# Latent attention: query blocks in alternating order, and the context products one slot later

**Trace summary.** How to read it: one execution, slowest core, us unless ns; L and a number is a source line. 1 busy time by engine, 2 the same in 40 slices (tenths; PEclk the granted TensorE clock), 3 DMA queues, 4 the chain that set the end, 5 groups by cost and what they waited for, 6 DMA issues and landing times.

```text
span 2826.6 us, 42358 instructions
## 1 busy us (share of the span) xinstructions
PE 2685.5 (95%) x15781; PEld 1357.9 (48%) x16048; DVE 1899.6 (67%) x2637; ACT 1090.0 (39%) x1665; POOL 1674.9 (59%) x916
## 2 busy tenths in 40 slices
PE   7999888999999999999899999888999999999998
PEld 4666554454444444444444444455554444444443
DVE  6888778575666674256999999777747656664043
ACT  3566566243333200014554343677743433331000
POOL 4777656336677679845348777711113566675884
PEclk9999999999999999999999999999999999999999
DMA  4122455631111153332213222598873111113332
GB/s 150 50 64 72 95 117 120 192 119 54 60 54 55 63 179 127 105 132 82 53 38 149 104 82 97 126 193 193 193 216 130 68 60 60 60 54 126 127 105 97
DMA packets 312622, 297.98 MB, mean 105 GB/s; under 512 B 252720, under 2 KB 252848, under 8 KB 312480
## 3 DMA queue, kind: packets, MB, share of 16 engines
q1 hardware_dynamic: 300672, 272.05, 33.6%
q10 hardware_dynamic: 11808, 23.99, 2.6%
HBM read 189.51 MB, written 35.70 MB: 80 GB/s over the span
## 4 chain that ended last, share of the span: by engine, by line
PE 78%; DVE 6%; issue 4%; DMA 4%; ACT 3%; POOL 2%; ACTq 1%; DVEq 0%; POOLq 0%; SPq 0%
PE ps L1684 23%; PE ps L327 20%; PE ps L309 14%; PE ps L2501 4%; DMA pt<-split 4%; PE ps L643 4%; PE ps L392 4%; PE ps L913 2%; PE ps L2012 2%; PE ps L649 1%; PE ps L2056 1%; DVE split L841 1%; PE ps L884 1%; PE ps L2518 1%; DVE prob L1028 1%
## 5 line engine op out<-in xcount | busy, mean ns | idle before, releaser
L266 POOL TENSOR_TENSOR w_hi<-w_stage,ones 128x1024 bf16<-128x1024 f32 (+1 forms) x115 | 237.6, 2066 | 139.7 <-PE ps L327 85.3
L269 POOL TENSOR_TENSOR w_lo<-w_stage,w_hi 128x1024 bf16<-128x1024 f32 (+1 forms) x115 | 266.5, 2317 | 9.0
L1501 DVE SCALAR_TENSOR_TENSOR x_res<-x_res,ps 128x1024 f32<-128x1024 f32 x32 | 39.0, 1218 | 319.6 <-PE ps L327 318.8
L327 PE MATMUL ps<-w_hi,hid_hi 128*128 128x512 bf16 x689 | 206.3, 379 | 1.6 <-POOL w_lo L269 0.8
L327 PE MATMUL ps<-w_hi,hid_lo 128*128 128x512 bf16 x690 | 206.5, 379 | 0.7
L327 PE MATMUL ps<-w_lo,hid_hi 128*128 128x512 bf16 x690 | 206.5, 379 | 0.7
L2501 PE MATMUL ps<-lat_hi,q_now 128*128 128x512 bf16 (+3 forms) x737 | 186.3, 325 | 5.5 <-DVE row_max L2566 5.5
L309 PE MATMUL ps<-xt_hi,w_hi 128*128 128x512 bf16 x598 | 178.8, 379 | 3.1 <-DVE score L2171 2.5
L309 PE MATMUL ps<-xt_hi,w_lo 128*128 128x512 bf16 x596 | 178.3, 379 | 0.6
L309 PE MATMUL ps<-xt_lo,w_hi 128*128 128x512 bf16 x592 | 177.6, 379 | 0.8
L1684 PE MATMUL ps<-xt_lo,w_hi 128*128 128x512 bf16 x426 | 161.6, 379 | 0.5
(11 more groups left out here) (305 smaller groups left out, 7513.8 us busy)
## 6 DMA issues: line engine op xcount, KB each, us to landing
w_stage<-in_l_up SPq DMA_DIRECT2D x88, 512.0 KB, 3.8
w_stage<-in_l_down SPq DMA_DIRECT2D x88, 512.0 KB, 3.7
w_stage<-in_l_o SPq DMA_DIRECT2D x32, 512.0 KB, 5.9
w_stage<-in_l_q SPq DMA_DIRECT2D x32, 512.0 KB, 5.4
q_split<-q_out SPq DMA_DIRECT2D x32, 512.0 KB, 2.6
q_now<-q_split SPq DMA_DIRECT2D x16, 1024.0 KB, 5.4
w_stage<-in_l_qkv SPq DMA_DIRECT2D x24, 512.0 KB, 4.1
x_spilled<-x_res ACTq DMA_DIRECT2D x16, 512.0 KB, 2.6
```

Of the source, the lines that this page charges most:

```text
L266: pool.tensor_tensor(hi, w_stage[slot][:, 0:cols], ones[:, 0:1].to_broadcast([P, cols]), ALU.mult).then_inc(w_cast[slot], 1)
L269: pool.tensor_tensor(lo, w_stage[slot][:, 0:cols], hi, ALU.subtract).then_inc(w_split[slot], 1)
L327: mm = pe.matmul(ps[:, bank + h, :], a[:, k, rows], w[:, h * HALF:(h + 1) * HALF], start=(k == first and m == 0), stop=(k == tiles - 1 and ...
```

**Old kernel.**

| what | value |
|---|---|
| time, median of 3 runs (lowest to highest) | 2830.73 us (2829.38 to 2832.75) |
| the profiled execution's time, and its span | 2828.45 us, 2826.6 us |
| TensorE busy over the span | 2685.5 us, 95% |
| scores of the latent attention (L2501), first and last start | 1793.3 to 2080.3 us |
| context products (L2518), first and last start | 1807.6 to 2091.2 us |
| stretch 1904 to 1941 us: TensorE, VectorE, ScalarE busy | 33.00, 29.26, 26.53 of 37.00 us |
| the same stretch: granted clock, DMA share | 1.00, 0.90 |
| DMA turns of the weights (L2606) | 128, median 3.9 us to landing |

**Task.**

```python
logits = jnp.einsum('bqhd,bqkd->bqhk', qb.astype(F32), k_sel) * scale
p = jax.nn.softmax(jnp.where(valid[:, :, None, :], logits, -jnp.inf), axis=-1)
return jnp.einsum('bqhk,bqkc->bqhc', p, k_sel[..., DSA_ROPE:])
...
o = jnp.einsum('bshc,hcd->bshd', ctx, w_uv).reshape(b, s, -1)
```

**Modification.** The query blocks of a head come in the order 7, 0, 6, 1, 5, 2, 4, 3. The context products, the scaling and the turn of the context each come one slot later. Four steps in turn now make the blocks 7, 6, 1, 0 or 5, 4, 3, 2, so the operations on a quad address two runs of two blocks instead of one run of four.

```diff
+LATENT_ORDER = (7, 0, 6, 1, 5, 2, 4, 3)
+
+def latent_block(t):
+    return LATENT_ORDER[t % TB]
...
-        SPLIT_LAG, PV_LAG, SCALE_LAG, CTX_LAG = 2, 5, 6, 7
+        SPLIT_LAG, PV_LAG, SCALE_LAG, CTX_LAG = 2, 6, 7, 8
...
         def half_views(t, pair):
 
-            cols = slice(HALF, SEQ) if t == 11 else slice(0, HALF)
-            return xt_hi[:, pair, cols], xt_lo[:, pair, cols], ps[:, quad_bank(t), :]
+            twos, _ = quad(t)
+            hi, lo = [x[:, pair, :].rearrange("p (a n) -> p a n", a=4)[:, twos, :] for x in (xt_hi, xt_lo)]
+            return hi, lo, ps[:, quad_bank(t), :].rearrange("p (a n) -> p a n", a=2)
...
         def quad(t):
 
-            i = query_block(t)
-            return slice(i, i + 4), t // 8
+            first, second = sorted({latent_block(t - n) // 2 for n in range(4)})
+            return slice(first, second + 1, second - first), t // 8
...
                 if t in (11, 15):
-                    blocks, _ = quad(t)
+                    blocks = sorted(latent_block(t - n) for n in range(4))
                     pe.wait_ge(t_cx, 4 * p + t // 4 + 1)
-                    for q, b in enumerate(range(blocks.start, blocks.stop)):
+                    for q, b in enumerate(blocks):
...
-                    dve.tensor_tensor(ctx[:, blocks, hh * 64:(hh + 1) * 64],
-                                      ps[:, quad_bank(t), blocks.start * 64:blocks.stop * 64].rearrange("p (b n) -> p b n", b=4),
-                                      inv7[:, hh, blocks].unsqueeze(2).to_broadcast([P, 4, 64]),
+                    dve.tensor_tensor(ctx[:, :, hh * 64:(hh + 1) * 64].rearrange("p (a b) n -> p a b n", b=2)[:, twos, :, :],
+                                      ps[:, quad_bank(t), :].rearrange("p (a b n) -> p a b n", a=4, b=2)[:, twos, :, :],
+                                      inverse.unsqueeze(3).to_broadcast([P, 2, 2, 64]),
                                       ALU.mult).then_inc(t_cx, 1)
```

More of the change, by code:

```diff
@@ L2462, in lat_split_views @@
         def lat_split_views(t):
-            i = query_block(t)
+            i = latent_block(t)
             pair = split7[t % 4][:, 0:i + 1, :, :]
@@ L2476, in quad, with in_twos @@
         def quad(t):
-            i = query_block(t)
-            return slice(i, i + 4), t // 8
+            first, second = sorted({latent_block(t - n) // 2 for n in range(4)})
+            return slice(first, second + 1, second - first), t // 8
+        def in_twos(ap):
+            return ap.rearrange("p (a b) -> p a b", b=2)
         def steps_behind(eng, pair, slot, kind, prev, lag):
@@ L2488, in latent_tensor @@
                 if kind:
-                    t, i, hh = slot, query_block(slot), slot // 8
+                    t, i, hh = slot, latent_block(slot), slot // 8
                     n = span[i]
@@ L2505, in latent_tensor @@
                 if t is not None:
-                    i, hh = query_block(t), t // 8
+                    i, hh = latent_block(t), t // 8
                     if prev is None and t == 0:
@@ L2561, in latent_vector @@
                 if kind:
-                    t, i = slot, query_block(slot)
+                    t, i = slot, latent_block(slot)
                     n = span[i]
@@ L2573, in latent_vector @@
                 if t is not None and t % 4 == 3:
-                    blocks, hh = quad(t)
+                    twos, hh = quad(t)
+                    inverse = in_twos(inv7[:, hh, :])[:, twos, :]
                     dve.wait_ge(t_pv, STEPS * p + t + 1)
-                    dve.reciprocal(inv7[:, hh, blocks], sum7[:, hh, blocks]).then_inc(t_ri, 1)
+                    dve.reciprocal(inverse, in_twos(sum7[:, hh, :])[:, twos, :]).then_inc(t_ri, 1)
                     if t < 8:
@@ L2602, in turn @@
             def turn(pair, t):
-                m = query_block(t) + 1
+                m = latent_block(t) + 1
                 wait_if(sp, t_pv, STEPS * pair + t - 3)
```

**Predicted.** The prediction took a VectorE-ScalarE loop to replace the waits for turned weights: 17.4 us plus 0.2 us scaling a head, saving about 2 us over 16 heads, with 1 to 2 us given back: 2830 us, within 2818 to 2844.

**Effect.** The edit hardly moved the run time (+0.19%).

The changed kernel takes 2834.71 us in the median of 20 runs (2832.61 to 2836.92), the kernel before 2829.97 us (2824.81 to 2832.75): ratio 1.0019, 95% interval 1.0014 to 1.0025. That is slower by 0.19%, or 4.7 us, and clear of noise.

What follows compares the result with a forecast made beforehand.

Steps and rivals of the forecast that it cites:

- The waits for the turned weights go: Latent attention, TensorE: nearly all of 22.4 us in 37 waits, and 34.8 us on weight loads, partly the same time, should go.
- A loop of maximum, exponential, high half and low half takes over: VectorE and ScalarE, steps two apart: 8, 7, 6, 5 blocks, 4 x (5.07 + 3.6) / 2 = 17.4 us a head.
- The failed step: Latent attention: 17.6 us a head over 16 heads saves about 2 us, 1 to 2 us go back, time stays 2830 us.
- 0.2 us of VectorE's gap: Scaling of the context, squeezed into a gap of the loop, adds some 0.2 us a head: 17.6 us.
- The head before, 17.68 us from one interval: Latent attention before the change: a head of eight steps repeats every 17.68 us, from 1024-wide starts at 1907.70 and 1925.38.
- The gain of 0.1 to 0.2 us a head: Latent attention: over 16 heads the change saves 16 x 0.1 to 0.2, about 2 us.
- The charge of 1 to 2 us for the end: End of the latent attention: the extra slot and a longer last block give 1 to 2 us back.
- The way to slower that was named: Loop without slack: every transfer or port wait adds straight; 0.6 us a head gives 2840 us; slower had chance 0.33.

**Why the prediction was wrong, and where it was right.**

The main cause: with the query blocks alternating, the latent attention runs at the pace of a loop between VectorE and ScalarE, 17.5 us a head, and in the first head of every pair but the first it takes 1.3 us more, nearly all of it at TensorE. There TensorE waits for the freshly scaled context, turns it, and only then begins the 1024-wide scores. A typical head took 17.68 us before, and 18.15 us with the change. The time went from 2829.97 to 2834.71 us.

- **The waits for the turned weights go: right.** TensorE waited 22.4 us for them between 1830 and 2080 us before, and in that stretch of the changed trace no such wait is listed. It is the later slot that does it. With the later slots and the old order the kernel took 2817.74 us, ratio 0.9962. With the alternating order and the old slots TensorE still waited 19.9 us for them, and the kernel took 2834.02 us, ratio 1.0018.

- **A loop of maximum, exponential, high half and low half takes over, at about 17.4 us a head, 17.6 us with the scaling: right.** VectorE's wait for the high half grew from 2.5 to 36.6 us. The head without the turn's wait took 17.50 us. With the turn of the context moved a slot later both heads took 17.6 us. With the maximum run ahead of the low half, which cuts the loop, that head took 15.71 us and the kernel 2825.23 us. The loop was not alone in it: in the last 7 us of that head TensorE's own work was as long as the loop and ended level with it.

- **The failed step: "about 17.6 us a head" for all 16 heads, so that 2 us are saved and given back.** The sum held VectorE's and ScalarE's work and left out TensorE's own order. The prediction named the scaling of the context only as 0.2 us of VectorE's gap. But the turn of the context stands one slot behind the scaling, and with the new distances that is the slot right ahead of the 1024-wide scores, the longest of all. TensorE waited only 0.41 us there, but everything behind it moved. The chain is 0.82 us of maximum, 0.18 and 0.44 us of scaling, 0.66 us of turn and 2.60 us of scores; from the 640-wide maximum to the next 1024-wide one it is 4.99 us (1925.83 to 1930.82), where the loop in the other head needs 3.90 us (1944.42 to 1948.32). Seen as whole heads that is 18.80 against 17.50 us, 1.3 us in each of 7 pairs, some 9 us; the first pair has no turn ahead of it. With the turn one slot later both heads took 17.6 us, as forecast, the stage was 8.6 us shorter, and the kernel took 2829.3 us, ratio 1.0004 (0.9994 to 1.0013). That it met the 2830 us so closely is partly luck, as that edit made the end of the program 2.1 us longer.

- **The small terms of the same sum.** The head before, 17.68 us from one interval, was right: it is the middle one of twelve, and the mean of 17.83 us comes mostly from one long head that the changed kernel has in the same place. The gain of 0.1 to 0.2 us a head is 0.08 us by the prediction's own figures (17.68 - 17.6), 1.3 us and not 2 us over 16 heads. The charge of 1 to 2 us for the end does not show: from the last 1024-wide maximum to the last turn of the context it is 26.8 us before and 26.9 us after, and to the end of the program 759.6 and 758.4 us. It may be there all the same, as TensorE's granted clock fell to 0.50 near the end in the kernel before and not in the changed one, which cost the kernel before up to 1.7 us (an estimate from the clock of these four microseconds).

- **The way to slower that was named (every wait falls straight into a loop without slack, 2840 us) was right in kind.** The wait was one on an engine and not on a transfer. A typical head came to 18.15 us, 0.55 us over the 17.6 us of the sum, against the 0.6 us named. Over the 17.68 us of before it is 0.47 us in 14 heads, 6.6 us; the first pair and the end of the program were a little shorter than before, and 4.7 us came out. A port may have had a small part: in the first head a 256-wide low half of 0.85 us, against 0.42 us without GpSimd beside it, stands in the chain, and all that comes ahead of the turn makes that head longer by 0.2 us.

The Trainium skill's "PSUM — Partial Sum Buffer", section "Engine vs sequencer instructions", says that TensorE may load weights ahead of running matmuls but starts and completes the matmuls themselves in program order. The changed trace agrees: the 1024-wide scores, whose buffer was free from 1926.65 us on, began at 1927.93 us, behind the turn at 1927.44 us that had waited 0.41 us for the scaled context.

What stays open: with the alternating order alone, 16 x (18.01 - 17.83) = +2.9 us would be the change by the heads, and +5.1 us came out by the ratio of 1.0018. In its trace the end of the program is as long as before (759.8 and 759.6 us); the profiled run was the fastest of its kernel. Why the wait for the scaled context did little harm in the descending order, where it was 0.7 us long ahead of the same scores, was not taken apart either.

**What to carry to other kernels.**

When a reorder evens out the load of a pipeline, follow each engine's issue order two slots round: alternating long and short steps at an even distance puts all long steps into one loop (8 + 7 + 6 + 5 blocks here instead of 8 + 6 + 4 + 2), and the loop can cost more than the waits that the order removes. Then look at every rare operation, such as one in four or eight steps, and ask which step stands right behind it in the queue: here a wait of 1.76 us ahead of a 768-wide step cost at most 0.2 us, and one of 0.41 us ahead of the 1024-wide step cost 1.1 us, so the length of a wait does not tell its price. Change the distance and the order one at a time; here the distance alone was worth 11 us, and the order lost all of it and 5 us more.

**What the runs showed that was not expected.**

- Two costs in one pipeline did not add up. Moving the turn gave 5.4 us, cutting the loop 9.5 us, both 20.3 us; with the loop cut alone the first head of a pair grew from 18.80 to 19.15 us. Cutting the loop had put a low half ahead of the scaling as well, 0.95 us in the chain, and the turn right ahead of the 1024-wide scores waits for the scaling.
- A change can cost at the end a part of what it gives in the middle. Moving the turn a slot later made the stage 8.6 us shorter and the rest of the program 2.1 us longer, as the last turn came 3.0 us later and TensorE stood still for 1.42 us behind it.
- A low half on VectorE can double beside GpSimd. The 256-wide one that starts at 1923.53 us in the changed trace, 0.04 us after the first of GpSimd's two copies of the values, took 0.85 us. The one at 1850.99 us, with both copies over at 1850.77 us, took 0.41 us, and one that began later into a copy (1905.13 us, the copy at 1904.75 us) took 0.50 us (start us, us):

```profile
1850.99 0.41 DVE L2572 TENSOR_TENSOR split<-prob,split 128x256 bf16<-128x256 f32 x1
...
1923.53 0.85 DVE L2572 TENSOR_TENSOR split<-prob,split 128x256 bf16<-128x256 f32 x1
```

GpSimd's timeline of the same stretch:

```profile
1923.49 0.61 POOL L2637 COPY v_now_hi<-val_hi 128x512 bf16 x1 [17.39 <-PE ps L2530]
1924.05 0.81 POOL L2637 COPY v_now_lo<-val_lo 128x512 bf16 x1
```

The Trainium skill's "GPSIMD Engine Reference", section "1. Specifications", says that the two engines share their way to SBUF and contend when a VectorE instruction has two SBUF inputs. The low half has two, and these rows agree; no run here took the copies away.
